# Hybrid decoder layer: last down projection in two token halves, root and norm of the latents issued apart from their sums

## The edit

There are two parts.

The down projection of the last step runs as two halves of 256 tokens, each of 8 blocks with 8 matmuls, multiply-add and square. The sum of the squares of the first half, its root and its products are issued between the blocks 3 to 7 of the second half; those of the second half come at the end. The last group's squares are still summed by 8 matmuls. The final norm of the group before (G = 2) stands between block 6 of the first half and block 2 of the second, where it stood between blocks 3 and 7 of the undivided projection; of its eight products four are now scaled on ScalarE and multiplied on Pool, where all eight were on VectorE. Stores of the last group go out by pairs of blocks and halves of the tokens.

In the attention stages, for the groups 1 to 3, the items of a latent statistic are issued apart. The kv sums stand ahead of the last latent's projection, their root behind its third matmul, and the kv norm behind the first matmul of the rope key's projection. The q sums stand behind the first key projection, their root behind the second, and the q norm behind the third.

```diff
--- before.py
+++ after.py
@@ -713,11 +713,8 @@
                         if j == 0:
                             st["b"] = rot.next()
                         mm(st["b"], None, None, ONESB, SQ[lat[m]], j == 0, j == len(ms) - 1, [bONES, bSQ[lat[m]]])
-                        if j == len(ms) - 1:
-                            rstd_rows(st["b"], RR[i], bRR[i], nf)
-                            then()
                     out.append(go)
-                return out
+                return out, [(0.0, lambda: rstd_rows(st["b"], RR[i], bRR[i], nf), None)], [(0.0, then, None)]
 
             def kv_norm():
                 for m in range(2):
@@ -775,10 +772,12 @@
 
             HT, bHT = HTG[min(G, 1)], bHTG[min(G, 1)]
             lats = [it(proj(rot, m, lat_after(m), G)) for m in range(5)]
-            kvstat = it(stat_items([0, 1], 0, 256, kv_norm))
+            kvs, kvr, kvn = stat_items([0, 1], 0, 256, kv_norm)
+            kvstat = it(kvs)
             rope = [[(6.0, rope_add, None)], [(4.0, lambda: rope_copy(0), None)], [(4.0, lambda: rope_copy(4), None)]]
             kr = it(group(rot, None, None, [(winr2(k), HT[:, k, :], [bWINR, bHT[k]]) for k in range(8)], rope_after))
-            qstat = it(stat_items([2, 3, 4], 1, 384, q_norm))
+            qs_, qr, qn = stat_items([2, 3, 4], 1, 384, q_norm)
+            qstat = it(qs_)
             kp = [it(group(rot, None, None, [(WKV[:, c, hp * 128:(hp + 1) * 128], KVN[:, c, :], [bWKV, bKN[c]])
                                              for c in range(2)], k_after(hp)), 1.5) for hp in range(4)]
             vp = [it(group(rot, None, None, [(KVN[:, c, j * 128:(j + 1) * 128], WKV[:, c, 512:1024], [bWKV, bKN[c]])
@@ -786,6 +785,16 @@
             vp.insert(0, [(0.0, v_ones, None)])
             qp = [it(group(rot, None, None, [(WQB[:, c, hh * 128:(hh + 1) * 128], QRAW[:, c, :], [bWQB, bQR[c]])
                                              for c in range(3)], q_after(hh)), 1.3, ("qp", G, hh)) for hh in range(8)]
+            if G == 0:
+                kvstat, qstat = kvstat + kvr + kvn, qstat + qr + qn
+            else:
+
+                lats[4] = lats[4][:3] + kvr + lats[4][3:]
+                kr = kr[:1] + kvn + kr[1:]
+                kp = [kp[0] + qstat, kp[1] + qr, kp[2] + qn, kp[3]]
+                qstat = []
+                lats = lats[:4] + [kvstat, lats[4]]
+                kvstat = []
             return lats, kvstat, kr, rope, qstat, kp, vp, qp
 
         def run_items(items):
@@ -1202,7 +1211,7 @@
                 lats, kvstat, kr, rope, qstat, kp, vp, qp = a_streams(G + 1, rotB)
                 body = lats + [kvstat, kr, qstat] + rope
                 if G == 2:
-                    filler += flat(spread(groups + body, adas(20, 24)) + kp + vp + qp)
+                    filler += flat(spread(groups + body[:-3], adas(20, 24)) + rope + kp + vp + qp)
                 else:
                     body = spread(body[3:], [[x] for x in square_items])
                     later = lats[:3] + body + kp + vp + qp[:5] + [x_sum_stream(rotB)] + qp[5:]
@@ -1311,30 +1320,94 @@
                     out=X1T[G][:, fb, :], in0=bk(b), scalar=MODCOL[:, 40 + fb:41 + fb], in1=X1T[G][:, fb, :],
                     op0=ALU.mult, op1=ALU.add), r=[bankb[b], bMOD[20 + fb // 2], bX1[G][fb]], w=[bX1[G][fb]])
                 if q == 3:
-                    square_of(G, fb, tree=G < NG - 1)
-                    if G == NG - 1 and fb % 3 == 2:
-                        S.op("act", lambda h, fb=fb: h.activation(out=X1T[G][:, fb, :], in_=X1T[G][:, fb, :], func=AF.Copy,
-                                                                  scale=GCOLS[:, 2, fb:fb + 1]),
-                             r=[bX1[G][fb], bCOLS], w=[bX1[G][fb]])
+                    square_of(G, fb, tree=True)
 
         def final(G):
-            last = G == NG - 1
+            shared = G == NG - 2
 
             def one(k):
-                if last and k % 3 == 2:
+                if shared and k % 2:
+                    S.op("act", lambda h: h.activation(out=X1T[G][:, k, :], in_=X1T[G][:, k, :], func=AF.Copy,
+                                                       scale=GCOLS[:, 2, k:k + 1]), r=[bX1[G][k], bCOLS], w=[bX1[G][k]])
                     S.op("pool", lambda h: h.tensor_tensor(out=X1T[G][:, k, :], in0=X1T[G][:, k, :], in1=RX2, op=ALU.mult),
                          r=[bX1[G][k], bRX2], w=[bX1[G][k]])
                 else:
                     S.op("dve", lambda h: h.scalar_tensor_tensor(
                         out=X1T[G][:, k, :], in0=X1T[G][:, k, :], scalar=GCOLS[:, 2, k:k + 1], in1=RX2, op0=ALU.mult, op1=ALU.mult),
                          r=[bX1[G][k], bCOLS, bRX2], w=[bX1[G][k]])
-                k0 = k if last else k - 1
-                if last or k % 2:
+                if k % 2:
                     od = S.dma("sp", lambda h: h.dma_start(
-                        out=out_d[G * 128:(G + 1) * 128, k0 * 512:(k + 1) * 512],
-                        in_=X1T[G][:, k0:k + 1, :].rearrange("p a b -> p (a b)")), bX1[G][k], r=bX1[G][k0:k + 1])
+                        out=out_d[G * 128:(G + 1) * 128, (k - 1) * 512:(k + 1) * 512],
+                        in_=X1T[G][:, k - 1:k + 1, :].rearrange("p a b -> p (a b)")), bX1[G][k], r=bX1[G][k - 1:k + 1])
                     S.final.append(od)
-            return in_parts(lambda: sums(G, not last), one, 4)
+            return in_parts(lambda: sums(G, True), one, 4)
+
+
+        bXH = [[Buf(f"XH{k}_{i}", bX1[NG - 1][0].alloc) for i in range(2)] for k in range(8)]
+        bRXH = [Buf(f"RXH{i}", bRX2.alloc) for i in range(2)]
+
+        def last_down(q, G, between):
+            s_, us = q % 2, (q * 4 + G) % 2
+            sq0 = sq2_ctr[0]
+            sq2_ctr[0] += 8
+            slots = [(sq0 + k) % NSQ2 for k in range(8)]
+            rs = [4, 5]
+            bSQH = [[Buf(f"SQH{k}_{i}", bSQ2[slots[k]].alloc) for i in range(2)] for k in range(8)]
+
+            def norm(i):
+                c0, c1 = i * 256, i * 256 + 256
+
+                def total():
+                    b = rotS.next()
+                    for k in range(8):
+                        mm(b, None, (c0, c1), ONESB, SQ2[slots[k]][:, c0:c1], k == 0, k == 7, [bONES, bSQH[k][i]])
+                    S.op("act", lambda h: h.activation(out=RX2[:, c0:c1], in_=bk(b, None, (c0, c1)), func=AF.Ln, scale=1.0 / D, bias=EPSC),
+                         r=[bankb[b], bEPS], w=[bRXH[i]] + ([] if i else [bRX2]))
+                    S.op("act", lambda h: h.activation(out=RX2[:, c0:c1], in_=RX2[:, c0:c1], func=AF.Exp, scale=-0.5),
+                         r=[bRXH[i]], w=[bRXH[i]])
+
+                def one(k):
+                    if k % 3 == 2:
+                        S.op("pool", lambda h: h.tensor_tensor(out=X1T[G][:, k, c0:c1], in0=X1T[G][:, k, c0:c1], in1=RX2[:, c0:c1],
+                                                               op=ALU.mult), r=[bXH[k][i], bRXH[i]], w=[bXH[k][i]])
+                    else:
+                        S.op("dve", lambda h: h.scalar_tensor_tensor(
+                            out=X1T[G][:, k, c0:c1], in0=X1T[G][:, k, c0:c1], scalar=GCOLS[:, 2, k:k + 1], in1=RX2[:, c0:c1],
+                            op0=ALU.mult, op1=ALU.mult), r=[bXH[k][i], bCOLS, bRXH[i]], w=[bXH[k][i]])
+                    if k % 2:
+                        od = S.dma("sp", lambda h: h.dma_start(
+                            out=out_d[G * 128:(G + 1) * 128, :].rearrange("p (k t) -> p k t", k=8)[:, k - 1:k + 1, c0:c1],
+                            in_=X1T[G][:, k - 1:k + 1, c0:c1]), bXH[k][i], r=[bXH[k - 1][i], bXH[k][i]])
+                        S.final.append(od)
+                return in_parts(total, one, 4)
+
+            def half(i, between):
+                c0, c1 = i * 256, i * 256 + 256
+                for fb in range(8):
+                    for f in between.get((i, fb), ()):
+                        f()
+                    b = rotD.next()
+                    for fc in range(8):
+                        mm(b, None, (c0, c1), WDN[s_][:, fc, fb * 128:(fb + 1) * 128], UT[us][:, fc, c0:c1], fc == 0, fc == 7,
+                           [bWDN[s_], bUT[us][fc]])
+                    S.op("dve", lambda h, b=b, fb=fb: h.scalar_tensor_tensor(
+                        out=X1T[G][:, fb, c0:c1], in0=bk(b, None, (c0, c1)), scalar=MODCOL[:, 40 + fb:41 + fb],
+                        in1=X1T[G][:, fb, c0:c1], op0=ALU.mult, op1=ALU.add),
+                         r=[bankb[b], bMOD[20 + fb // 2], bX1[G][fb]], w=[bXH[fb][i]] + ([] if i else [bX1[G][fb]]))
+                    S.op("act", lambda h, fb=fb: h.activation(out=SQ2[slots[fb]][:, c0:c1], in_=X1T[G][:, fb, c0:c1], func=AF.Square),
+                         r=[bXH[fb][i]], w=[bSQH[fb][i]] + ([] if i else [bSQ2[slots[fb]]]))
+                    if fb % 3 == 2:
+                        S.op("act", lambda h, fb=fb: h.activation(out=X1T[G][:, fb, c0:c1], in_=X1T[G][:, fb, c0:c1], func=AF.Copy,
```

(15 more changed lines are left out.)

## The computation

```python
# batch 8, seq 2048, width 1024, D_FF 4096, latents: q 384, kv 256
q  = einsum('bsr,rhd->bshd', rmsnorm(q_lat, g_qa), w_qb)     # q latents: blocks 2, 3, 4
kv = einsum('bsr,rhd->bshd', rmsnorm(kv_lat, g_kva), w_kvb)  # kv latents: blocks 0, 1
...
x = x + g1 * einsum('bse,ed->bsd', mix, w_o[l])
h = rmsnorm(x, norm_mlp_g[l]) * (1.0 + sc2) + sh2
u = square(relu(einsum('bsd,df->bsf', h, w_up[l])))
x = x + g2 * einsum('bsf,fd->bsd', u, w_down[l])
return rmsnorm(x, final_g)   # x * rsqrt(mean(x*x) + eps) * g
```

## Baseline

| | value |
|---|---|
| time, median of 3 runs | 945.23 us (944.41 to 946.27) |
| the profiled execution's own time | 945.04 us |
| span of its slowest core (core 3) | 943.4 us |
| spans of all cores | 939.6 to 943.4 us |
| mean granted TensorE clock of the cores | 0.955 to 0.961 |
| busy share: TensorE, ScalarE, VectorE, Pool | 88%, 54%, 44%, 18% |
| the chain that ended last: TensorE, VectorE, ScalarE, DMA | 74%, 9%, 6%, 5% |

### Profiler output for the unedited kernel

How to read it: one execution, slowest core, us unless ns; L and a number is a source line. 1 busy time by engine, 2 the same in 40 slices (tenths; PEclk the granted TensorE clock), 3 DMA queues, 4 the chain that set the end, 5 groups by cost and what they waited for, 6 DMA issues and landing times.

```text
span 943.4 us, 13041 instructions; the slowest of 8 cores (939.6 to 943.4 us)
## 1 busy us (share of the span) xinstructions
PE 829.5 (88%) x4263; PEld 376.0 (40%) x4263; DVE 412.7 (44%) x673; ACT 507.5 (54%) x750; POOL 172.0 (18%) x182
## 2 busy tenths in 40 slices
PE   1758759877988899997998999999999999999994
PEld 0324323433443344443443444444444444444441
DVE  2264778757564752447843122221112222111566
ACT  3056465667776788884886433234443223445543
POOL 6040211212112110345640000000000000003331
PEclk9969979989999899998999999999999999999997
DMA  8993322432320052207838005040143100000224
GB/s 187 167 155 101 101 46 57 101 79 46 56 46 1 1 134 46 90 1 217 141 49 130 1 1 90 11 79 1 22 67 59 32 1 1 1 1 1 90 90 179
DMA packets 13585, 63.11 MB, mean 67 GB/s; under 512 B 1728, under 2 KB 1984, under 8 KB 9808
## 3 DMA queue, kind: packets, MB, share of 16 engines
q0 software_dynamic: 8192, 36.02, 23.5%
q1 hardware_dynamic: 5328, 26.27, 8.2%
HBM read 89.90 MB, written 8.39 MB: 104 GB/s over the span
## 4 chain that ended last, share of the span: by engine, by line
PE 74%; DVE 9%; ACT 6%; DMA 5%; issue 4%; POOL 1%; DVEq 0%; ACTq 0%; SPq 0%; POOLq 0%
PE ps L508 65%; PE ps L1021 5%; PE ps L965 5%; DMA arena<-wada 4%; DVE arena L1009 2%; ACT arena L990 2%; DMA arena<-xt 1%; DVE arena L1055 1%; DVE arena L563 1%; DVE arena L1057 1%; ACT arena L512 1%; DVE arena L1328 1%; ACT arena L1278 1%; ACT arena L514 1%; ACT arena L554 0%
## 5 line engine op out<-in xcount | busy, mean ns | idle before, releaser
L508 PE MATMUL ps<-arena 128*128 128x512 bf16 (+3 forms) x3623 | 742.2, 351 | 89.7 <-DMA arena<-wada 25.2
L508 PEld LDWEIGHTS ps<-arena 128*128 128x128 bf16 x3623 | 319.3, 99 | 474.8 <-issue 146.6
L1310 DVE SCALAR_TENSOR_TENSOR arena<-ps,arena 128x512 f32<-128x512 f32 x128 | 95.8, 750 | 314.5 <-PE ps L508 314.5
L1297 ACT ACTIVATE arena<-ps 128x512 f32<-128x512 f32 x128 | 76.4, 597 | 210.3 <-PE ps L508 209.8
L990 ACT ACTIVATE arena<-ps 128x1024 bf16<-128x1024 f32 x158 | 158.8, 1020 | 53.4 <-PE ps L965 27.5
L659 POOL TENSOR_TENSOR arena<-arena 128x512 f32<-128x512 f32 (+2 forms) x49 | 64.0, 1307 | 188.1 <-ACT arena L1156 186.9
L1021 PE MATMUL ps<-arena 128*128 128x512 bf16 (+1 forms) x320 | 87.9, 357 | 9.3 <-DVE arena L1009 8.7
L965 PE MATMUL ps<-arena 128*128 128x512 bf16 (+1 forms) x320 | 88.0, 358 | 3.6 <-ACT arena L990 2.6
L1298 ACT ACTIVATE arena<-arena 128x512 bf16<-128x512 f32 x128 | 80.9, 632 | 12.2 <-ACT arena L1297 0.6
L1013 POOL TENSOR_TENSOR arena<-arena 128x512 bf16<-128x512 f32 x32 | 41.9, 1311 | 201.1 <-ACT arena L1012 109.3
L1156 ACT ACTIVATE arena<-arena 128x512 bf16<-128x512 f32 x56 | 35.4, 632 | 43.0 <-DVE arena L1310 35.6
(11 more groups left out here) (62 smaller groups left out, 360.9 us busy)
## 6 DMA issues: line engine op xcount, KB each, us to landing
arena<-wada POOLq DMA_DIRECT2D x24, 512.0 KB, 7.4
arena<-xt SPq DMA_DIRECT2D x8, 1024.0 KB, 8.9
arena<-xt SPq DMA_DIRECT2D x4, 2048.0 KB, 13.5
arena<-wup POOLq DMA_DIRECT2D x8, 1024.0 KB, 13.5
arena<-wdn POOLq DMA_DIRECT2D x8, 1024.0 KB, 19.4
out<-arena SPq DMA_DIRECT2D x12, 512.0 KB, 3.1
arena<-win POOLq DMA_DIRECT2D x11, 256.0 KB, 40.5
arena<-wo POOLq DMA_DIRECT2D x1, 2048.0 KB, 21.3
```

The source lines that it names most:

```text
L508: S.op("pe", lambda h: h.matmul(bk(bank, rows, cols), lhsT=lhsT, rhs=rhs, start=start, stop=stop), r=r, w=[bankb[bank]])
L1297: S.op("act", lambda h, b=b, rs=rs: h.activation(out=TMP[rs], in_=bk(b), func=AF.Relu), r=[bankb[b]], w=[bTMP[rs]])
L1310: S.op("dve", lambda h, b=b, fb=fb: h.scalar_tensor_tensor(out=X1T[G][:, fb, :], in0=bk(b), scalar=MODCOL[:, 40 + fb:41 + fb], in1=X1T[G][ ...
```

## Measured

The kernel now needs 0.52% less time.

| | before | after |
|---|---|---|
| time, median of 5 runs each, side by side | 944.94 us (944.24 to 946.27) | 940.22 us (939.21 to 940.99) |
| ratio, 95% interval | | 0.9948 (0.9934 to 0.9963) |
| spans of the cores | 939.6 to 943.4 us | 932.9 to 937.7 us |
| mean granted TensorE clock of the cores | 0.955 to 0.961 | 0.964 to 0.976 |
| start of the MLP's last relu, median of the cores | 897.8 us | 888.7 us |

The kernel is 4.7 us faster. The last two lines of the table split the gain: all work up to the last relu ends 9.1 us earlier, and the stretch behind it, which holds the last down projections, takes 2.3 us longer.

The account below looks back on a forecast made before the run. It took the tail's chain through several engines and, in attention, VectorE blocked behind Exp as what costs time. Terms: 945.2 + 0 (tail) - 2.0 (attention) = 943.2 us, range 939.8 to 946.4.

Parts of the forecast that it names:

- nothing from the tail: Tail: the 4.4 us saved by halves is given back, end at 940.0 against 939.84, so the change is 0.
- a tenth of VectorE's 20.6 us comes back: 2.0 us: Attention stages: of VectorE's waits behind Exp, 13.3 and 7.3 us in eight places, a tenth is regained, 2.0 us.
- 11.4 us in all: Attention stages: the total time TensorE was said to wait for VectorE's masks in the kernel before.
- TensorE's work there is unchanged: Attention stages: TensorE's work was taken as the same before and after, with no gain or loss entered.
- The way to slower: Attention stages: third key projection waits for the q sums' bank behind Ln, three times 1.9 us, 948.9 us; chance of slower 0.16.
- halves save 4.4 us behind the last block: Tail chain with 256 columns: 0.4, 1.9 and 3.0 us in place of 0.75, 2.9 and 6.1, 4.4 us less.
- the last multiply-add starts about 4.6 us late: Tail: six first-half products among the last four multiply-adds, done at 935.1; the last one started at 930.10 before.
- an Ln near 29.9 us: Tail: the first half's Ln waits until Pool ends its four products of 1.72 us, at 929.8 in span time.
- so it waits for Pool: Tail: the first half's Ln overwrites RX2, so waits for Pool until 929.8, though its sum is ready near 926.

## Afterwards

### Why the prediction was right in direction and half the size

Forecast were 943.2 us, a gain of 2.0 us, all of it from the attention stages and nothing from the tail. Measured were 940.22 against 944.94 us, a gain of 4.7 us. That it lies in the range given (939.8 to 946.4), near its lower end, is in part luck, since two errors cancel in part: the attention stages gave 9 us and not 2, the tail cost 2 to 3 us and not 0.

**The main cause of the gain: the latents' norm on VectorE no longer stands directly behind ScalarE's Exp.** Each engine takes its instructions in the order of issue. The norm waited for Ln and Exp, which themselves stood in ScalarE's queue among the softmax exponentials, and all that VectorE had to do behind the norm waited too: masks for the product with V and evacuations of PSUM banks. On one core VectorE idled 17.1 us so between 110 and 430 us, in six places; after the change 0. TensorE's waits for masks fell from 17.8 to 8.9 us. With the attention part alone the kernel took 0.9905 of the time before (0.9877 to 0.9932), 9 us less. With only the norm moved, and sums and root back at their old place, it took 0.9880 (0.9855 to 0.9905), with the sums and the root moved ahead and the norm straight behind the root 1.0018 (1.0001 to 1.0035). This last kernel differs from the one with the attention part alone by the norm's place and nothing else. So the place of the norm carries the gain, and that of the sums none of it. How the blocked VectorE costs TensorE its time is seen in single places of the trace; that it adds up to 9 us is not shown, for the waits for masks fell to 10.5 us in the kernel with the sums ahead too, which gained nothing.

**The step that was mis-sized** is "a tenth of VectorE's 20.6 us comes back: 2.0 us". The mechanism was named rightly and the waits were read from the right lines, but the tenth came from no row. 3.5 of the 20.6 us belong to the first token group, which is not changed. Of the other 17.1 us a gain of about half that size came back. One reading was too small: "11.4 us in all" for VectorE's masks leaves out the second line of the same view, in which TensorE's product with V waits for masks for another 8.7 us. The trace of before held a better measure: TensorE waited 17.8 us for masks on that core between 110 and 430 us, and these waits had to be matched in time with VectorE's idle stretches, as at 120 us, where 3.62 us of VectorE were followed by 1.78 us of TensorE. "TensorE's work there is unchanged" put a second term at nothing: from the 21st softmax exponential to the last, 8.4 us less on that core, TensorE stood still 4.8 us less and was busy 3.6 us less with the same matmuls, at a granted clock of 0.98 instead of 0.96. Whether the clock rose because of the fewer waits was not separated.

**The way to slower was there, inside the gain.** The prediction's strongest rival was that TensorE would want the bank of a sum while its Ln still stands in ScalarE's queue, three times 1.9 us. It happened in three places, each behind the Ln of the q sums as the rival had it, and these waits took 5.8 us where such waits had taken 1.9 before; the longest was 3.1 us. With sums and root kept together the wait was 1.9 us again and the kernel 2.5 us faster than the attention part as changed (933.99 against 936.48 us); the norm stood in other places there too, so the 2.5 us are not the bank's alone. It did not turn the sum, because the norm's move outweighed it.

**The tail: nearly the right size of delay, from the wrong mechanism.** Forecast was that halves save 4.4 us behind the last block and that the last multiply-add starts about 4.6 us late, because the first half's Ln must wait until Pool has read the shared root. Measured were 3.8 us saved and 6.3 us late, so 2.3 to 2.4 us lost; with the tail part alone the kernel took 1.0031 of the time before (1.0011 to 1.0050). But with a root buffer of its own for the last group, which takes Pool's hold away, the Ln came at the same 31.35 us after the last relu and the tail took the same 45.95 us. Forecast had been an Ln near 29.9 us. What came late in front of it was VectorE's queue, as the trace has it:

- In the whole projection a pair of products of the group before (1.41 us) stood beside each of four multiply-adds (0.75 us); four such blocks took 8.1 us from multiply-add to multiply-add (922.00 to 930.10), where TensorE's matmuls need 6.9 (32 of 0.216). In halves one product stands on VectorE beside each of four multiply-adds of a half block, and they again take 8.1 us (913.47 to 921.58), but TensorE needs only 3.7 us for them (32 of 0.116). So the norm of the group before takes the same time as before and now has half the matmuls beside it. The banks fill up, and TensorE stood still for 3.01 us.
- Moving half of these products to Pool did not relieve VectorE: with Pool at work beside them the other half took 1.72, 1.47 and 1.37 us instead of 0.75. Four products cost 5.3 us, where eight had cost 4 x 1.41 = 5.6 us. This makes 2.3 us of the delay.
- The first half's own products stand in front of the last multiply-adds. With those moved behind the second half's root, the stretch from the last relu to the end fell from 45.95 to 44.43 us. This part is worth 1.5 us.
- The first product of the group before stands directly behind its root's Exp, and VectorE idled 1.45 us there, with the multiply-add of the next half block behind it: the fault that the same change mends in the attention stages.

The step of the tail that failed is thus "so it waits for Pool": it looked at which buffer is free and not at the queues in the same stretch. It also took four products moved to Pool as taken off VectorE. The rows of before would have shown a part: a product took 0.70 us of VectorE in the pairs and 1.01 us beside Pool at the end; with 0.44 us for a multiply-add and 0.93 us of TensorE for a half block that is an estimate of 0.8 to 2.1 us for four of them. The shares of the first, second and last item are read from the trace; no run took the norm of the group before out of the stretch or put it back on VectorE, so they are not isolated.

### What to carry to other kernels

On an engine that runs in order, an instruction that waits for a long chain elsewhere costs what stands behind it: find the first consumer of each root, reciprocal or exponential in the trace, look at the idle time in front of it and at who waits for the work behind it, and issue it later. Leave the producer where it is, unless its inputs are late; a sum issued far ahead of its reader only holds a PSUM bank. When a last stage is cut in halves, the work placed between its blocks must be spread over twice as many of them, or the engine that evacuates sets the pace.

### What the runs showed of the hardware

- Pool's products beside VectorE's slow VectorE down by nearly as much as they take off it. The same 128x512 f32 product from SBUF took VectorE 0.75 us alone and 1.72, 1.47 and 1.37 us with a Pool product of 1.27 us beside it. Four products kept on VectorE cost 5.3 us of it, where all eight had cost 5.6. ScalarE is not the cause, as its scale of 0.70 us (from 915.51) ran beside the product of 0.75 us too. Each of the three slow products ended 0.54 to 0.56 us behind the end of the Pool product beside it, wherever the two had begun, while multiply-adds with one input in PSUM took 0.47 us beside Pool as well as without it. The Trainium skill, Perfetto Trace Analysis, section Optimizing Scalar/DVE Operations, says that Pool (GpSimd) and VectorE share an SBUF read port, so that moving work from one to the other might not help. By that rule, the trace agrees: 0.3 us of VectorE were freed by four products moved.
- A matmul of 256 columns costs little more than half of one with 512 even with a new weight tile each time: 24 took 2.78 us (0.116 us each) in the changed kernel, where 65 of 512 columns took 14.04 us (0.216 us each) in the kernel before. Cutting the projection in halves cost TensorE 0.008 us for each of its 128 matmuls, 1 us in all, and no more.
